# Streaming encoder layer on eight cores: the history strips' states in pairs of strips and halves of the channels, the first norm's gamma and beta scaled later, and a later turn for the residual rows

## The chip, the cores and the metric

The kernel runs on the eight cores of one Trainium2 chip. Each core computes its own share of the tokens and no data passes between cores. The metric is the device time of the slowest core in microseconds (us). TensorE, VectorE, ScalarE, GpSimd and SyncE are written PE, DVE, ACT, POOL and SP, as in the profile.

## The reference, cut to what matters

The reference is one layer over a prompt (4 x 4096 rows of 1024) and a sample group (32 x 64 rows). Half of the mixer's width is windowed attention, the other half a complex-diagonal state-space model:

```python
proj = x @ w_in                                  # q, k, v, u
_, _, hr, hi = associative_scan(combine, (a_re, a_im, bu_re, bu_im))   # h[t] = a*h[t-1] + B u[t], complex
y = Re(C h) + D u;  y = gelu(y);  y = y * sigmoid(y @ w_glu + b_glu)
h = layer_norm(ALPHA * x + concat(attention, y) @ w_out)  # "first norm": gamma ln1_g, beta ln1_b
y = layer_norm(ALPHA * h + (silu(h @ w_gate) * (h @ w_up)) @ w_down)
```

A core owns 2048 rows of the prompt and 256 rows of the sample group. To start the state-space model in the middle of a prompt it also runs the 2048 rows ahead of its own, of which only the projection `u` and the final state are wanted.

## The kernel before, in words

There are two parts with a barrier of all engines between them: `_front` (up to and with the first norm) and `_ffn` (gate, up, down and the second norm).

**Front.** Rows are worked in nine strips of 512 (the ninth, the sample strip, has 256). Strips 0 to 3 are the history. For a strip PE turns the normalised rows `xb` (transposes, L523), ACT moves them to `tT` with gain and bias (L883), and PE projects them (L541 for `u`). For a history strip `u` goes to `uprev`, 4 groups of 128 channels by 2048 columns, one group for each `ct`. Then `states` (L606) makes each chunk of 8 rows into one input of the recurrence: for each of 4 `ct` and 2 components, 8 rows `r` by 4 row groups `jj` of the array, so 256 matmuls with 32 rows of weights and 64 moving columns (the 64 chunks of the strip, read with a step of 8 elements). They write all four banks of the PSUM tile `BIG`, and the last one counts up `s_mm`. `states_turning(s, nxt)` weaves the transposes of strip `nxt` in between: groups 0 and 1, states of `ct` 0, group 2, states of `ct` 1, group 3, states of `ct` 2 and 3. `proj(nxt)` after it waits until ACT has moved group 3.

DVE takes the states up in `states_prev` (L1287). `rotate` (L1256) multiplies `BIG` by tables of cosine and sine (4 operations of 1024 elements, L1267), counts up `s_fr` (PE may write `BIG` again), and combines the products (2 operations of 1024). Two scans of 1040 elements (L1284) follow, then four products of 16 elements into `ht` and two sums of 16 into slot 0 of `M`, the start of the next strip. The last history strip also makes `Hc`, the carried state, by the factor `flag`. DVE's order there is: `states_prev(0)`, `ln0(4)` (the input norm's statistics of strip 4), `states_prev(1)`, `states_prev(2)`, `ln0(5)`, `states_prev(3)`. After `ln0(4)` POOL writes `xb` for strip 4 (L1557), which PE's next transposes need.

**FFN.** 2304 rows in three passes of 768. In a pass PE runs 22 steps `j`; each is two units (512 and 256 columns) of gate and up matmuls (L1788), 16 each. For a unit ACT computes SiLU into `sgq` (L1822), DVE multiplies it with the up half into `actT` (L1890), and PE may be three units ahead, as six PSUM banks hold gate and up. Units 0 to 2 have already been multiplied by PE at the end of the front (`ffn_early`). POOL loads the weights `wgu` of a step four steps ahead into four buffers; SP loads the down weights `wdn` in pass 0. Before all this ACT waits for four broadcast rows (`G1`, `B1`, `G2`, `B2` from `gbc`, semaphore `cg`) and scales `G1` and `B1` by ALPHA (L1813, L1814). These serve the residual rows only.

Then come the six row tiles `n` of a pass: PE makes 44 down matmuls (L1800) in two halves, DVE adds the residual (L1851) and frees the bank, takes statistics and, by way of POOL, makes the scale; ACT applies it, POOL multiplies and DVE adds (`y_add`). The residual rows of a tile, `r1q`, have four buffers: they are loaded by SP (`load_r`, L1730), scaled on ACT (`r_apply`, L1809), multiplied by `G1` on DVE (`r_mul`, L1842) and added `B1` on POOL (`r_add`, L1921). Tiles 0 to 3 of a pass are taken up during the steps 14 to 18. Tile n + 4 is loaded once DVE has used tile n, and each of the three engines takes it up at the end of its own work on tile n.

## Time and profile before

| what | us |
|---|---|
| median of 3 runs | 1117.91 |
| lowest and highest | 1102.24 and 1218.37 |
| the profiled execution | 1100.94 |
| span of its slowest core (2) | 1099.4 |
| spans of the eight cores | 1086.6 to 1099.4 |
| PE busy in the span | 933.8 (85%) |
| DVE busy in the span | 529.3 (48%) |

Times below are from one profiled execution, on the slowest core, counted from the start of its span. A row of the timeline merges equal instructions in sequence: start, length, engine, line, operation, out<-in, shapes, count, and in brackets the idle time of that engine ahead of it with what ended it. "issue" is time in which the engine waited for nothing that the profile shows.

### The profile page before, as it was taken

To read this page: it belongs to the slowest core of one execution; us is meant where nothing else is said; L and a number is where in the kernel's file an instruction comes from. 1 tells how busy PE (TensorE), PEld (TensorE's weight loads), DVE (VectorE), ACT (ScalarE), POOL (GpSimd) and SP (SyncE) were. 2 spreads that over 40 slices of the span, in tenths; PEclk is the share of its full clock that TensorE was granted. 3 is DMA by queue.
4 is the path that set the end of the run, shared out by engine and by line. 5 is a ranking of instruction groups with operands and counts; after the bars stand their busy time and mean duration, and the time that the engine had idled before them with its cause. 6 is when DMAs were issued, how large, how long until landed. Compare 5 with 4: busy or idle time off the path is not lost.

```text
span 1099.4 us, 22584 instructions; the slowest of 8 cores (1086.6 to 1099.4 us)
## 1 busy us (share of the span) xinstructions
PE 933.8 (85%) x8708; PEld 529.1 (48%) x8708; DVE 529.3 (48%) x930; ACT 372.7 (34%) x561; POOL 297.4 (27%) x259
## 2 busy tenths in 40 slices
PE   1588888789889888776639999899999989999986
PEld 0255554435445446444325565345556435655532
DVE  6999784656756747453212232442223343223254
ACT  5654435344465464443221231212122112113110
POOL 2278230430520510502001023421104322013142
PEclk9887787998998998895969999999999999999998
DMA  8945425633514223049158995208865414865011
GB/s 209 234 112 77 97 41 121 112 78 114 118 36 137 85 97 107 2 140 191 57 148 194 227 193 83 77 39 194 170 100 87 93 48 124 162 98 96 21 58 77
DMA packets 47352, 122.46 MB, mean 111 GB/s; under 512 B 8400, under 2 KB 20432, under 8 KB 47248
## 3 DMA queue, kind: packets, MB, share of 16 engines
q0 software_dynamic: 16592, 45.91, 26.8%
q1 hardware_dynamic: 30656, 75.10, 21.7%
q8 instruction: 72, 1.18, 0.4%
q14 instruction: 32, 0.26, 0.1%
HBM read 142.84 MB, written 30.10 MB: 157 GB/s over the span
## 4 chain that ended last, share of the span: by engine, by line
PE 66%; DVE 17%; issue 7%; ACT 3%; DMA 3%; POOL 2%; DVEq 1%; SPq 0%; POOLq 0%; ACTq 0%
PE BIG L1788 19%; PE d_down L1800 12%; PE ACC L1788 10%; PE ACC L734 6%; PE BIG L623 4%; PE ACC L545 3%; PE ACC L541 3%; DVE stats L1117 1%; PE ACC L705 1%; DVE M L1102 1%; DVE G L1284 1%; PE ACC L695 1%; DMA d_r1q<-z_sc 1%; PE ACC L736 1%; PE TP L523 1%
## 5 line engine op out<-in xcount | busy, mean ns | idle before, releaser
L1788 PE MATMUL BIG<-d_hT,d_wgu 128*128 128x256 bf16 (+1 forms) x1376 | 232.4, 327 | 23.7 <-DVE d_actT L1890 23.7
L1788 PEld LDWEIGHTS BIG<-d_hT,d_wgu 128*128 128x128 bf16 x1376 | 135.2, 98 | 113.9 <-issue 24.4
L1800 PE MATMUL d_down<-d_wdn,d_actT 128*128 128x512 bf16 x792 | 175.3, 384 | 9.0 <-DVE d_z L1851 9.0
L1890 DVE TENSOR_TENSOR d_actT<-BIG,d_sgq 128x512 bf16<-128x512 f32 (+1 forms) x88 | 49.0, 558 | 185.9 <-PE BIG L1788 156.8
L1800 PEld LDWEIGHTS d_down<-d_wdn,d_actT 128*128 128x128 bf16 x792 | 78.2, 99 | 105.0 <-issue 14.8
L1788 PE MATMUL ACC<-d_hT,d_wgu 128*128 128x256 bf16 (+1 forms) x688 | 118.0, 325 | 0.5 <-DVE d_actT L1890 0.5
L1915 POOL DMA_DIRECT2D d_wgu<-w_gate_up x62 | 33.2, 535 | 272.0 <-PE BIG L1788 189.2
L1822 ACT ACTIVATE d_sgq<-BIG 128x512 bf16<-128x512 f32 (+1 forms) x88 | 43.0, 490 | 170.9 <-PE BIG L1788 163.3
L541 PE MATMUL ACC<-tT,w_inb 128*128 128x512 bf16 (+1 forms) x288 | 76.0, 425 | 16.1 <-ACT sg L983 5.5
L1788 PEld LDWEIGHTS ACC<-d_hT,d_wgu 128*128 128x128 bf16 x688 | 67.2, 98 | 44.8 <-issue 1.0
L523 PE MATMUL TP<-identb,xb 128*128 128x128 bf16 x416 | 35.7, 239 | 45.0 <-ACT xb L854 30.9
L734 PE MATMUL ACC<-w_outb,catT 128*128 128x512 bf16 x288 | 68.2, 379 | 5.7 <-DVE Atok L1418 5.5
L1830 ACT ACTIVATE d_z<-d_z,d_nmr,d_rstd 128x1024 f32<-128x1024 f32 x17 | 21.1, 1241 | 146.7 <-DVE d_nmr L1863 146.7
L883 ACT ACTIVATE tT<-TP,gcol_t 128x512 bf16<-128x512 bf16 (+1 forms) x88 | 58.2, 739 | 19.5 <-PE TP L523 19.2
L1890 DVE TENSOR_TENSOR d_actT<-ACC,d_sgq 128x512 bf16<-128x512 f32 (+1 forms) x44 | 24.5, 558 | 77.6 <-PE ACC L1788 77.1
L1540 POOL TENSOR_TENSOR rstd<-rstd,mhalf 128x2 f32<-128x2 f32 x26 | 18.5, 711 | 160.3 <-DVE rstd L1123 160.3
L541 PEld LDWEIGHTS ACC<-tT,w_inb 128*128 128x128 bf16 x288 | 30.3, 109 | 58.2 <-issue 39.1
L523 PEld LDWEIGHTS TP<-identb,xb 128*128 128x128 bf16 x416 | 27.8, 107 | 51.9 <-issue 51.3
L1444 DVE TENSOR_TENSOR xr<-ACC,xr 128x512 f32<-128x512 f32 x36 | 24.9, 691 | 55.9 <-PE ACC L736 55.9
L1851 DVE TENSOR_TENSOR d_z<-d_down,d_r1q 128x512 f32<-128x512 f32 x36 | 24.7, 687 | 56.1 <-PE d_down L1800 55.8
L1921 POOL TENSOR_TENSOR d_r1q<-d_r1q,d_B 128x1024 f32<-128x1024 f32 x18 | 46.2, 2586 | 18.5 <-DVE d_r1q L1842 18.4
L1822 ACT ACTIVATE d_sgq<-ACC 128x512 bf16<-128x512 f32 (+1 forms) x44 | 21.6, 490 | 80.8 <-PE ACC L1788 80.1
(199 smaller groups left out, 1349.9 us busy)
## 6 DMA issues: line engine op xcount, KB each, us to landing
d_wgu<-w_gate_up POOLq DMA_DIRECT2D x66, 512.0 KB, 7.7
z_sc<-xr SPq DMA_DIRECT2D x18, 512.0 KB, 4.4
d_r1q<-z_sc SPq DMA_DIRECT2D x18, 512.0 KB, 12.4
xt<-xprev SPq DMA_DIRECT2D x16, 512.0 KB, 17.9
xt<-xmain SPq DMA_DIRECT2D x16, 512.0 KB, 6.2
xr<-xmain SPq DMA_DIRECT2D x16, 512.0 KB, 10.6
y_main<-d_yo SPq DMA_DIRECT2D x16, 512.0 KB, 2.7
wdn_bf<-w_down POOLq DMA_DIRECT2D x11, 512.0 KB, 11.0
```

The source lines that it names most:

```text
L523: ins = pe.transpose(out=bank[:, k2 * 512 + m * 128:k2 * 512 + (m + 1) * 128], in_=xb[:, m, kt * 128:(kt + 1) * 128], identity=identb[:])
L541: ins = pe.matmul(bank[:, 0:W], lhsT=w_inb[:, kt, c0:c0 + 128], rhs=tT[:, kt, 0:W], start=st, stop=sp_)
L545: ins = pe.matmul(bank[:, 0:W], lhsT=w_inb[:, kt, c0:c0 + 128], rhs=tT[:, kt, 0:W], start=st, stop=sp_)
L623: ins = pe.matmul(BIG[:, jj, col:col + nch], lhsT=Wst[jj * 32:(jj + 1) * 32, ct, T - 1 - r, comp, :], rhs=uc[jj * 32:(jj + 1) * 32, :, r], ...
L734: pe.matmul(out, lhsT=catT[:, kt, m * 128:(m + 1) * 128], rhs=w_outb[:, kt, h * 512:(h + 1) * 512], start=kt == 0, stop=False)
L883: ins = act.activation(out=dst[:, kt, 0:WID[s]], in_=bank[:, k2 * 512:k2 * 512 + WID[s]], func=AF.Identity, scale=gcol[:, gi, kt:kt + 1], ...
L1788: ins = pe.matmul(gu_bank(u, g)[:, 0:cn], lhsT=wgu[b][:, kt, g * 128:(g + 1) * 128], rhs=hT[p % 2][:, kt, c0:c0 + cn], start=kt == 0, stop ...
L1800: ins = pe.matmul(dnb[h][:], lhsT=actT[:, j, n * 128:(n + 1) * 128], rhs=wdn[:, j, h * 512:(h + 1) * 512], start=j == 0, stop=j == NJ - 1)
L1822: act.activation(out=sgq[u % 2][:, 0:cn], in_=gu_bank(u, 0)[:, 0:cn], func=AF.Silu).then_inc(si, 1)
L1890: dv.tensor_tensor(out=actT[:, j, c0:c0 + cn], in0=gu_bank(u, 1)[:, 0:cn], in1=sgq[u % 2][:, 0:cn], op=ALU.mult).then_inc(am, 1)
L1915: pl.dma_start(out=wgu[b][:].rearrange("p a b -> p (a b)"), in_=dr["w_gu"][q % NJ]).then_inc(w_in[b], 16)
L1921: pl.tensor_tensor(out=r1q[n % 4][:], in0=r1q[n % 4][:], in1=B1[:], op=ALU.add).then_inc(r_b, 1)
```

## The change

1. History states go by pairs of strips and halves of the channels. `states_pair(k)` takes strips 2P and 2P+1 (P = k // 2) and `ct` 2h and 2h+1 (h = k % 2). A matmul has 128 moving columns and there are 128 of them in a step instead of 256. There are still four steps at the same four places of PE's program, with four `s_mm` counts, but in `pair_turning` the transposes of group 3 now come last. DVE's `states_prev(k)` works on the same 2048 elements of state inputs per component and step, but in other pieces: 8 rotations of 512 elements instead of 4 of 1024, 4 scans of 520 instead of 2 of 1040, and the small operations on the carried state twice (8 wide, for the first and for the second strip of the pair) instead of once (16 wide), with their waits. Steps 2 and 3 begin with two small copies out of `Hc`, and the factor `flag` is applied in both.
2. ACT no longer waits for `cg` and scales `G1` and `B1` at the start of the FFN. It does so after step j = 8 of pass 0.
3. In the down stage ACT, DVE and POOL take up the residual rows of tile n + 3 at the end of their work on tile n (n at least 1 in the pass) instead of tile n + 4. The loads stay where they were.

```diff
-                        uc = chunks(u2[s % 2][:, ct, 0:WID[s]] if is_out(s) else uprev[:, ct, s * 512:(s + 1) * 512])
+                        uc = chunks(u2[s % 2][:, ct, 0:WID[s]])
...
+                def states_pair(k, parts=(0, 1)):
+                    P, half = k // 2, k % 2
+                    if parts[0] == 0:
+                        if k == 0:
+                            pe.wait_ge(tp_ev, TP_AT[("wst", 7)] + 1)
+                        for n in range(4):
+                            wait_acc_free(pe, ("proj", 2 * P + 1, n))
+                        if k > 0:
+                            pe.wait_ge(s_fr, k)
+                    for i in parts:
+                        ct = 2 * half + i
+                        uc = chunks(uprev[:, ct, P * 1024:(P + 1) * 1024])
+                        for comp in range(2):
+                            col = (i * 2 + comp) * 2 * NC
+                            for r in range(T):
+                                for jj in range(4):
+                                    ins = pe.matmul(BIG[:, jj, col:col + 2 * NC],
+                                                    lhsT=Wst[jj * 32:(jj + 1) * 32, ct, T - 1 - r, comp, :],
+                                                    rhs=uc[jj * 32:(jj + 1) * 32, :, r], start=r == 0, stop=r == T - 1,
+                                                    tile_position=(jj * 32, 0), skip_group_check=True)
+                        if i == 1:
+                            ins.then_inc(s_mm, 1)
...
+                def pair_turning(k, nxt):
+                    transposes("x", nxt, (0, 1))
+                    states_pair(k, (0,))
+                    transposes("x", nxt, (2,))
+                    states_pair(k, (1,))
+                    transposes("x", nxt, (3,))
...
-                states_turning(0, 2)
+                pair_turning(0, 2)
                 proj(2, range(4))
-                states_turning(1, 3)
+                pair_turning(1, 3)
                 proj(3, range(6))
-                states_turning(2, 4)
+                pair_turning(2, 4)
...
-                states(3)
+                states_pair(3)
...
+                def states_prev(k):
+                    P, half = k // 2, k % 2
+                    js = slice(8 * half, 8 * half + 8)
...
+                    for comp in range(2):
+                        if P > 0:
+                            own.did(dv.tensor_copy(out=pair_slots(M, comp, 0)[:, :, 0], in_=Hc[:, comp, js]))
+                    dv.wait_ge(s_mm, k + 1)
+                    for buf, tab in ((M, cosT), (G, sinT)):
+                        for comp in range(2):
+                            for q in range(2):
+                                ins = dv.tensor_tensor(out=pair_slots(buf, comp, q)[:, :, 1:NC + 1]...,
+                                    in0=S[:, :, comp, :, q, :], in1=tab[:, js, 1:NC + 1]..., op=ALU.mult)
...
+                    for q in range(2):
+                        for comp in range(2):
+                            own.did(dv.tensor_tensor_scan(out=G[:, comp, q * w:(q + 1) * w], ...))
+                        own.settle()
...
+                    if P == 1:
                         for comp in range(2):
-                            ts(Hc[:, comp], mslot(M, comp)[:, :, 0], flag[:, 0:1], ALU.mult)
+                            ts(Hc[:, comp, js], Hc[:, comp, js], flag[:, 0:1], ALU.mult)
```

ScalarE in the FFN, then VectorE, then GpSimd:

```diff
-                act.wait_ge(cg, 64)
-                act.mul(out=G1[:], in_=G1[:], mul=ALPHA)
-                act.mul(out=B1[:], in_=B1[:], mul=ALPHA).then_inc(a_g, 1)
...
+                        if p == 0 and j == 8:
+                            act.wait_ge(cg, 64)
+                            act.mul(out=G1[:], in_=G1[:], mul=ALPHA)
+                            act.mul(out=B1[:], in_=B1[:], mul=ALPHA).then_inc(a_g, 1)
...
-                        if n + 4 < (p + 1) * NTT:
-                            r_apply(n + 4)
+                        if p * NTT < n and n + 3 < (p + 1) * NTT:
+                            r_apply(n + 3)
...
-                        if n + 4 < NTT:
-                            r_mul(t0 + n + 4)
+                        if n >= 1 and n + 3 < NTT:
+                            r_mul(t0 + n + 3)
...
-                        if n + 4 < t0 + NTT:
-                            r_add(n + 4)
+                        if t0 < n and n + 3 < t0 + NTT:
+                            r_add(n + 3)
```

## Rows read from the trace of the kernel before

**Rows 1.** The page: chain by engine; down matmuls with their idle time and its releaser.

```profile
PE 66%; DVE 17%; issue 7%; ACT 3%; DMA 3%; POOL 2%; DVEq 1%; SPq 0%; POOLq 0%; ACTq 0%
...
L1800 PE MATMUL d_down<-d_wdn,d_actT 128*128 128x512 bf16 x792 | 175.3, 384 | 9.0 <-DVE d_z L1851 9.0
```

**Rows 2.** Windows: span, busy us per engine (count), granted clock, DMA share, GB/s.

```profile
545.00:569.00 24.00, 0.79 (x6) 0.43 (x4) 1.02 (x2) 6.02 (x9) 0.68 (x2) 0.50 0.61 153
569.00:676.00 107.00, 107.00 (x657) 64.67 (x655) 27.96 (x46) 24.51 (x45) 21.28 (x24) 0.99 0.83 177
```

**Rows 3.** Timeline of the FFN's start, several engines.

```profile
547.97 0.10 POOL L1917 MEMSET d_mhalf<- 128x1 f32 x1 [8.84 <-POOLq L208]
550.65 0.34 SPq L1754 DMA_DIRECT2D d_G<-gbc  x1
563.56 1.28 ACT L1813 ACT_TABLE_LOAD   x1 [17.18 <-DMA d_B<-gbc]
564.85 1.06 ACT L1813 ACTIVATE d_G<-d_G 128x1024 f32<-128x1024 f32 x1
566.76 0.85 ACT L1822 ACTIVATE d_sgq<-BIG 128x512 bf16<-128x512 f32 x2
568.47 6.83 PE L1788 MATMUL BIG<-d_hT,d_wgu 128*128 128x256 bf16 x32 [23.21 <-DVE d_actT L1890]
```

**Rows 4.** The tile d_wgu from 545 to 700: time of its loads.

```profile
DMA to landing us min/median/max: 5.5/8.7/10.7
```

**Rows 5.** The tile d_r1q from 550 to 680: loads and first use.

```profile
L1730 SPq DMA_DIRECT2D d_r1q<-z_sc x4: 426/590/701, 608.7 to 619.8; - x4
L1809 ACT ACTIVATE d_r1q<-d_r1q,nmr,rstd x4: 1230/1230/1230, 639.0 to 654.6; 128x1024 f32<-128x1024 f32 x4
DMA to landing us min/median/max: 10.3/15.5/19.5
```

**Rows 6.** Timeline of pass 0's down stage, several engines.

```profile
699.65 0.38 SPq L1730 DMA_DIRECT2D d_r1q<-z_sc  x1
704.11 1.24 ACT L1809 ACTIVATE d_r1q<-d_r1q,nmr,rstd 128x1024 f32<-128x1024 f32 x1 [4.80 <-DMA d_r1q<-z_sc]
705.45 1.23 DVE L1842 TENSOR_TENSOR d_r1q<-d_r1q,d_G 128x1024 f32<-128x1024 f32 x1 [6.30 <-ACT d_r1q L1809]
706.60 0.68 DVE L1851 TENSOR_TENSOR d_z<-d_down,d_r1q 128x512 f32<-128x512 f32 x1
```

**Rows 7.** Timeline of PE in the first and the last of three down stages.

```profile
707.42 30.34 PE L1800 MATMUL d_down<-d_wdn,d_actT 128*128 128x512 bf16 x132 [3.09 <-DVE d_z L1851]
...
1061.24 28.65 PE L1800 MATMUL d_down<-d_wdn,d_actT 128*128 128x512 bf16 x132 [3.05 <-DVE d_z L1851]
```

**Rows 8.** Windows, columns as in rows 2: just after the first down stage's wait.

```profile
708.00:711.40 3.40, 3.40 (x10) 1.22 (x8) 2.29 (x7) 0.31 (x1) 1.73 (x2) 0.51 0.02 5
```

**Rows 9.** Timeline of the history stage, PE, ACT and DVE.

```profile
77.60 3.88 PE L623 MATMUL BIG<-a_uprev,Wst 32*128 32x64 bf16 x128
77.77 1.45 ACT L883 ACTIVATE tT<-TP,gcol_t 128x512 bf16<-128x512 bf16 x2 [3.31 <-PE TP L523]
...
101.27 3.30 PE L623 MATMUL BIG<-a_uprev,Wst 32*128 32x64 bf16 x107 [3.22 <-issue]
...
112.68 2.34 DVE L1267 TENSOR_TENSOR G<-BIG,sinT 128x1024 f32<-128x1024 f32 x2
...
115.12 1.05 PE L523 MATMUL TP<-identb,xb 128*128 128x128 bf16 x16 [0.74 <-POOL xb L1557]
...
117.59 4.54 DVE L1284 TENSOR_TENSOR_SCAN G<-rho,M 128x1040 f32<-128x1040 f32 x2
...
122.24 0.19 DVE L1102 TENSOR_TENSOR ht<-G,cosT 128x16 f32<-128x16 f32 x1
...
122.38 1.91 PE L623 MATMUL BIG<-a_uprev,Wst 32*128 32x64 bf16 x60 [3.49 <-issue]
```

**Rows 10.** Timeline of PE in the sample strip's states.

```profile
485.23 2.98 PE L623 MATMUL BIG<-u,Wst 32*128 32x32 bf16 x187
```

More of the change, by code:

```diff
@@ L608, in states @@
                     if cts[0] == 0:
-                        if s == 0:
-                            pe.wait_ge(tp_ev, TP_AT[("wst", 7)] + 1)
                         for n in range(4):
@@ L614, in states @@
                             pe.wait_ge(at_ex, 2 * (row0(s) + TILES[s]))
-                        elif s > 0:
+                        else:
                             pe.wait_ge(s_fr, s)
                     for ct in cts:
-                        uc = chunks(u2[s % 2][:, ct, 0:WID[s]] if is_out(s) else uprev[:, ct, s * 512:(s + 1) * 512])
+                        uc = chunks(u2[s % 2][:, ct, 0:WID[s]])
                         for comp in range(2):
@@ L1260, in rotate @@
                         dv.wait_ge(hT_o, 16 * (s - NPREV - 1))
-                    if s >= NPREV:
-                        for comp in range(2):
-                            own.did(dv.tensor_copy(out=mslot(M, comp)[:, :, 0], in_=Hc[:, comp]))
+                    for comp in range(2):
+                        own.did(dv.tensor_copy(out=mslot(M, comp)[:, :, 0], in_=Hc[:, comp]))
                     dv.wait_ge(s_mm, s + 1)
@@ L1286, in scan, with pair_slots @@
                     own.settle()
-                def states_prev(s):
-                    rotate(s)
-                    scan(0, 16 * (NC + 1), rho[:].rearrange("p j s -> p (j s)"))
-                    g = [mslot(G, comp)[:, :, NC] for comp in range(2)]
-                    c, sn = cosT[:, :, NC], sinT[:, :, NC]
-                    tt(ht[:, 0], g[0], c, ALU.mult)
-                    tt(ht[:, 1], g[1], sn, ALU.mult)
-                    tt(ht[:, 2], g[1], c, ALU.mult)
-                    tt(ht[:, 3], g[0], sn, ALU.mult)
-                    own.settle()
-                    tt(mslot(M, 0)[:, :, 0], ht[:, 0], ht[:, 1], ALU.subtract)
-                    tt(mslot(M, 1)[:, :, 0], ht[:, 2], ht[:, 3], ALU.add)
-                    if s == NPREV - 1:
-                        own.settle()
+                def pair_slots(buf, comp, q):
+                    return mslot(buf, comp)[:, 8 * q:8 * q + 8]
@@ new lines, in states_prev @@
+                def states_prev(k):
+                    P, half = k // 2, k % 2
+                    js = slice(8 * half, 8 * half + 8)
+                    S = BIG[:].rearrange("p a (c b q n) -> p c b a q n", c=2, b=2, q=2)
+                    own.settle()
+                    for comp in range(2):
[5 more added lines that the diff above has]
+                            for q in range(2):
+                                ins = dv.tensor_tensor(
+                                    out=pair_slots(buf, comp, q)[:, :, 1:NC + 1].rearrange("p (c a) n -> p c a n", a=4),
+                                    in0=S[:, :, comp, :, q, :],
+                                    in1=tab[:, js, 1:NC + 1].rearrange("p (c a) n -> p c a n", a=4), op=ALU.mult)
+                                if buf is G and comp == 1 and q == 1:
+                                    ins.then_inc(s_fr, 1)
+                                else:
+                                    own.did(ins)
+                    own.settle()
+                    dv.wait_ge(s_fr, k + 1)
+                    for comp, op in ((0, ALU.add), (1, ALU.subtract)):
+                        tt(mslot(M, comp)[:, :, 1:NC + 1], mslot(M, comp)[:, :, 1:NC + 1],
+                           mslot(G, 1 - comp)[:, :, 1:NC + 1], op)
+                    own.settle()
+                    w = 8 * (NC + 1)
+                    table = rho[:].rearrange("p j s -> p (j s)")[:, half * w:(half + 1) * w]
+                    c, sn = cosT[:, js, NC], sinT[:, js, NC]
+                    for q in range(2):
+                        for comp in range(2):
+                            own.did(dv.tensor_tensor_scan(out=G[:, comp, q * w:(q + 1) * w], data0=table,
+                                                          data1=M[:, comp, q * w:(q + 1) * w], initial=0.0, op0=ALU.mult,
+                                                          op1=ALU.add))
+                        own.settle()
+                        g = [pair_slots(G, comp, q)[:, :, NC] for comp in range(2)]
+                        tt(ht[:, 0, 0:8], g[0], c, ALU.mult)
+                        tt(ht[:, 1, 0:8], g[1], sn, ALU.mult)
+                        tt(ht[:, 2, 0:8], g[1], c, ALU.mult)
+                        tt(ht[:, 3, 0:8], g[0], sn, ALU.mult)
+                        own.settle()
+                        for comp, op in ((0, ALU.subtract), (1, ALU.add)):
+                            dst = Hc[:, comp, js] if q else pair_slots(M, comp, 1)[:, :, 0]
+                            tt(dst, ht[:, 2 * comp, 0:8], ht[:, 2 * comp + 1, 0:8], op)
+                        own.settle()
+                    if P == 1:
```

## The prediction

> **What bounds the kernel now.** I read the chain of waits first. Two thirds of it are PE and 17% DVE [rows 1], so time is gained where PE stands still, or where PE's own work shrinks. The windows by stage come next. In pass 0 of the FFN PE is busy for all of 107.00 us at a granted clock of 0.99, so nothing is to be had there; in the 24 us ahead of it PE is busy for 0.79 us at 0.50 [rows 2]. The timeline of that stretch names the wait. The barrier is passed at 547.97 (POOL's first instruction); ACT stands until 563.56, when the last of the broadcast rows has landed; it loads its table, scales G1 and B1, and only its SiLU at 566.76 lets DVE make `actT` and PE go on at 568.47, after 23.21 us [rows 3]. Nothing that PE does there needs G1 or B1.
>
> The next place is the down stage: PE waits 9.0 us in all for DVE's `d_z` [rows 1], one wait in each pass, the first of 3.09 and the last of 3.05 us [rows 7]. Its cause is an order of instructions. The load for tile 5 is asked for at 699.65; ACT has tile 5's rows at 704.11, DVE multiplies them at 705.45, and only behind that, at 706.60, adds tile 2, whose down product had long been there [rows 6]. DVE stood 6.30 us in `r_mul(5)` [rows 6]. So a row that is needed three tiles later holds up the tile that PE waits for.
>
> Last the history stage, from 70 to 165 us. PE and the DVE-POOL side take turns there: PE waits 0.74 us for POOL's `xb` at 115.12, and twice stands over 3 us in the middle of a run of state matmuls with nothing to wait for ("issue", 3.22 and 3.49 us) [rows 9].
>
> **The start of the FFN.** From ACT's table load to PE's restart there are 568.47 - 563.56 = 4.91 us, of which the two scalings are 566.76 - 564.85 = 1.91 [rows 3]. Without the wait and the scalings ACT starts at the barrier: PE restarts at 547.97 + 4.91 - 1.91 = 550.97, which is 17.5 us earlier. The slow start after the idle time (the first 32 matmuls take 6.83 us, at clock 0.50 ahead of them [rows 2, 3]) is paid in either case, since PE still stands some 5 us. Nothing else becomes due sooner than it can be: G1 and B1 are used first by `r_mul(0)`, behind step 15. The scalings themselves, 1.91 us, now stand between the SiLU of units 17 and 18. PE may be three units ahead, a step takes it 107.00 us / 20.5 = 5.2 us [rows 2], and ACT is busy for 24.51 of 107 us there [rows 2], so they cost nothing; without that lead they would cost 1.9 us. Term: -17.5.
>
> **The transfers under it.** The four broadcast rows (12.9 us from 550.65 to 563.56 [rows 3]) now run beside pass 0's own loads, and DMA is already busy for 0.83 of that pass [rows 2]. Weights land in 8.7 us, at most 10.7 [rows 4], and are asked for three steps, 15.6 us, before use: 4.9 us to spare. The residual rows of tile 0 are asked for at 608.7, land at most 19.5 us later, at 628.2, and are used at 639.0 [rows 5]: 10.8 us to spare, though they go through SP's queue behind the broadcast rows. If all 12.9 us came on top of either, 12.9 - 4.9 = 8 us would be lost on weights and 2.1 on residual rows. I take 0, since the share of 0.83 leaves 18 us of the pass to catch up, and keep 0 to +8.
>
> **The later turn of the residual rows.** Tile 4's rows are now taken up behind tile 1's work and tile 5's behind tile 2's, some 9.5 us after the load was asked for at least, while a load lands in about 4.5 (699.65 to 704.11 [rows 6]). So DVE finds them ready, and its 1.23 us lies in the gap before the next half tile (44 matmuls of a tile take 28.65 / 3 = 9.55 us [rows 7]). Their first use, tile 4's add, is two tiles away; ACT's 1.24 us and POOL's add follow in that time. SP's queue keeps its order, and `y_add` stays ahead of `r_mul`, so stores go out no later. All 9.0 us of waiting go [rows 1]. The first stage's 132 matmuls behind the wait take 30.34 us, the last stage's 28.65 [rows 7]; the difference is a stretch in which the granted clock fell to 0.51 right after PE had stood [rows 8]. The second stage looks like the first (30.34). Without the wait both go: 2 x 1.69 = 3.4 us. Term: -12.4, with bounds -9.0 (the clock falls anyway) and -12.4.
>
> **The history's states, PE.** 128 matmuls with 64 columns take 3.88 us, 30.3 ns each [rows 9]; 187 with 32 columns take 2.98 us, 15.9 ns each [rows 10]. Time goes with the columns. One more doubling gives 15.9 + 3 x 14.4 = 59 ns for 128 columns, so a step takes 128 x 59 = 7.6 us instead of 256 x 30.3 = 7.8: no gain. Bounds: 30.3 ns (halved, -3.9 a step) and the double, 61 ns.
>
> The 32-column row also bears on a rule of the Trainium skill ("TensorE: Matmul & The Clock Gate", section "Wait — 56ns, not 53.3ns?"): start to start never drops below about 25 ns however few columns. By it a step of 256 would be near its floor, and half the instructions would save up to 3.2 us of it. The trace has 15.9 ns, below that floor, so the measurement decides.
>
> What does change is the order: the last transposes of strip `nxt` used to be followed by 128 state matmuls (3.88 us) while ACT moved them (1.45 us [rows 9]); now `proj` follows at once and waits. That is about 1.6 us at each of three turnings. Against it stand the "issue" waits, 3.22 and 3.49 us [rows 9]. They fall in the fastest run of instructions; in the new form instructions come at half the rate, so they may shrink. Unknown, between all and none; I take half.
>
> On this the Trainium skill ("Runtime: NRT & Kernel Launch", section "Instruction fetch mechanics") says that instructions come in blocks of 256 and that the crossing is mostly hidden. By it these waits would be no matter of fetching and would stay, and the history would cost 2 us more than I take. Whether they are fetching no row here shows.
>
> **The history's states, DVE.** Two rotations of 1024 take 2.34 us, 1.17 each; an operation of 512 elements with one operand in PSUM takes 0.68 [rows 9, 6]. Eight of these are 5.4 against 4.7: +0.8 at most. Two more scans and six more small operations at 0.19 each [rows 9] are +1.5 at most, for the 1040-wide pair (4.54) splits without more work. Together 0.8 to 2.3 a step; I take 1.5. Steps 1 to 3 lie beside PE's work (DVE waits for PE before each of them). Step 0 does not: `ln0(4)`, POOL's `xb` and PE's transposes at 115.12 are queued behind it, and that wait was already there (0.74 us). So +1.5 once. Only the third turning adds to it in full, since the first two end in that same wait: +1.5 + 1.6 - 3.49 / 2 = +1.3. Bounds: with no "issue" wait left -0.4, with all of them the first two turnings are 3.2 late, 2.5 beyond the 0.74 of that wait, so 2.5 + 1.6 = +4.1.
>
> **The sum.** 1100.94 (the profiled execution) - 17.5 - 12.4 + 1.3 = 1072.3, 2.6% less. That execution stands 1.5% below the median of the runs shown, 1117.91, and 0.1% below the lowest, 1102.24; the same spread above 1072 reaches 1088.
>
> **Rivals.** (1) The broadcast rows' transfers come due in pass 0: for it speaks the DMA share of 0.83, against it the room in rows 4 and 5. 1072 + 8 = 1080. (2) The down stage's wait only moves: POOL's or DVE's turn at tile 2 is now the crowded one, and of 12.4 us nothing is won; for it, both `y_add` and `r_mul` now stand behind one tile; against it, 9.55 us for about 6 us of work. 1085. (3) Wide state matmuls run concurrently in the four row groups and cost 30.3 ns: steps 2 and 3 gain 3.9 each, the first two are hidden behind `xb`: 1072 - 8 = 1064. Against it, rows 9 and 10. (4) The other side: matmuls with 128 columns at a step of 8 elements clash in the four row groups and cost far more than by the columns. 29 us over four steps of 128 are 57 ns more for each, 116 instead of 59; from there it decides, and at 160 ns the time is 1072 + 52 = 1124. Nothing in the rows shows more than proportional growth.
>
> **Chances.** My forecast 0.62, (1) 0.15, (2) 0.10, (3) 0.08, (4) 0.05. The range 1060 to 1092 holds (3), the forecast with its bounds and the spread of runs, (1) and (2). 2% (about what a measurement of this kernel can tell from no change) is 1079 against the profiled execution: the forecast and (3) lie below, though the forecast's bounds and the runs' spread put a fifth of it above; (1) and (2) lie at or above. Faster 0.62 x 0.85 + 0.08 + 0.25 x 0.3 = 0.68, slower 0.04, same 0.28.
>
> **What would show it.** PE's idle time at the FFN's start falls from 23 to 5 or 6 us and ACT's table load comes right behind the barrier. L1800's idle time for `d_z` is near 0 and its three runs take about 57 us each without a stretch at half the clock. Pass 0 stays at 107 us; a longer one, with PE waiting for `d_wgu` or ACT for `d_r1q`, is (1). State matmuls last 57 to 61 ns apart for 128 columns; at 30 it is (3), at over 100 (4). PE is at `proj(4)` at 129.5 plus or minus 3 us, and idles a little longer for `xb` before. The prediction is wrong if the gain at the barrier is under 14 us or the history takes over 5 us more.

## The result, and the profile after

| what | before | after |
|---|---|---|
| median of the comparison, us | 1110.08 | 1071.84 |
| lowest and highest of it | 1101.38 and 1218.37 | 1070.79 and 1075.04 |
| ratio, with its 95% interval | | 0.9733 [0.9696, 0.9769] |
| profiled execution, span of its slowest core | 1100.94, 1099.4 | 1070.79, 1069.3 |
| PE busy in that span | 933.8 (85%) | 935.3 (87%) |

The medians are of four runs each (before: the three of the table above and one more). The change makes the kernel 2.7% faster. PE's busy time is the same to 0.2%; what went is time in which it stood. In many executions one pair of neighbouring cores shows a mean granted clock of about 0.90 instead of 0.92 to 0.93 and spans 10 to 15 us longer, which the four runs of the changed kernel do not have and most of e1 to e3, e5 and e6 below do, so stages are compared mostly on cores without it.

The start of the FFN, on core 1, the slowest. Timeline, several engines (start, length, engine, line, operation; idle time ahead and what ended it in brackets):

```profile
547.82 0.10 POOL L1984 MEMSET d_mhalf<- 128x1 f32 x1 [8.91 <-POOLq L208]
547.88 1.28 ACT L1885 ACT_TABLE_LOAD   x1 [1.52 <-PEq L208]
549.17 0.87 ACT L1885 ACTIVATE d_sgq<-BIG 128x512 bf16<-128x512 f32 x2
550.24 0.35 SPq L1820 DMA_DIRECT2D d_G<-gbc  x1
550.90 7.51 PE L1854 MATMUL BIG<-d_hT,d_wgu 128*128 128x256 bf16 x32 [5.66 <-DVE d_actT L1957]
...
590.64 0.38 ACT L1885 ACTIVATE d_sgq<-ACC 128x256 bf16<-128x256 f32 x1 [2.00 <-PE ACC L1854]
590.92 1.05 ACT L1889 ACTIVATE d_G<-d_G 128x1024 f32<-128x1024 f32 x1
591.87 1.05 ACT L1890 ACTIVATE d_B<-d_B 128x1024 f32<-128x1024 f32 x1
593.24 0.60 ACT L1885 ACTIVATE d_sgq<-BIG 128x512 bf16<-128x512 f32 x1 [0.33 <-PE BIG L1854]
```

The barrier is where it was (547.82, [rows 3]: 547.97). PE restarts 3.08 us after it instead of 20.50, and its idle time there is 5.66 instead of 23.21. The scalings at 590.92 cost ACT 1.9 us of a gap that it had anyway: its next SiLU still waits 0.33 us for PE. Pass 0 and the first down stage, windows with the columns of [rows 2], and the down matmuls on the page and in PE's timeline:

```profile
551.00:658.00 107.00, 107.00 (x649) 64.27 (x649) 27.95 (x45) 26.36 (x47) 21.24 (x24) 0.98 0.92 207
658.00:720.00 62.00, 62.00 (x297) 28.79 (x296) 30.40 (x51) 9.69 (x9) 20.32 (x14) 1.00 0.23 68
```

```profile
L1866 PE MATMUL d_down<-d_wdn,d_actT 128*128 128x512 bf16 x792 | 171.4, 379 | 0.0
```

```profile
658.80 57.14 PE L1866 MATMUL d_down<-d_wdn,d_actT 128*128 128x512 bf16 x264
830.87 57.14 PE L1866 MATMUL d_down<-d_wdn,d_actT 128*128 128x512 bf16 x264
```

In pass 0 PE is busy for all of 107.00 us with 207 GB/s moved instead of 177. The down stage has no idle time (9.0 us before [rows 1]) and no stretch at half the clock: 171.4 instead of 175.3 us busy. The history stage, PE's timeline on core 1:

```profile
97.44 3.79 PE L645 MATMUL BIG<-a_uprev,Wst 32*128 32x128 bf16 x64
101.17 1.03 PE L523 MATMUL TP<-identb,xb 128*128 128x128 bf16 x8
104.10 9.07 PE L541 MATMUL ACC<-tT,w_inb 128*128 128x512 bf16 x32 [1.90 <-ACT tT L913]
...
116.60 1.05 PE L523 MATMUL TP<-identb,xb 128*128 128x128 bf16 x16 [2.00 <-POOL xb L1623]
117.59 3.79 PE L645 MATMUL BIG<-a_uprev,Wst 32*128 32x128 bf16 x64
121.32 1.04 PE L523 MATMUL TP<-identb,xb 128*128 128x128 bf16 x8
122.29 0.39 PE L645 MATMUL BIG<-a_uprev,Wst 32*128 32x128 bf16 x4
124.36 3.57 PE L645 MATMUL BIG<-a_uprev,Wst 32*128 32x128 bf16 x60 [1.68 <-issue]
127.86 1.04 PE L523 MATMUL TP<-identb,xb 128*128 128x128 bf16 x8
130.69 5.54 PE L541 MATMUL ACC<-tT,w_inb 128*128 128x512 bf16 x14 [1.80 <-ACT tT L913]
```

64 wide matmuls take 3.79 us, 59 ns each, the forecast figure. PE now waits 1.8 to 1.9 us for `tT` before each projection, and 2.00 us for `xb` at 116.60 instead of 0.74 at 115.12 [rows 9]. The "issue" waits nearly went. Over all history states, before (core 2), then after:

```profile
L623 PE MATMUL BIG<-a_uprev,Wst 32*128 32x64 bf16 x1024 | 32.6, 289 | 9.0 <-issue 8.8
L645 PE MATMUL BIG<-a_uprev,Wst 32*128 32x128 bf16 x512 | 30.4, 399 | 1.9 <-issue 1.7
```

By core they are 5.0 to 9.3 us before and 0 to 2.9 us after.

### The profile page after: what moved, and what is told of

Same layout as the page of the kernel before. It is cut to its first block and busy times, and to the rows that moved or that the text cites. A ratio compares the mean times of both kernels' runs of the same rounds, so it can differ in the third digit from the quotient of the medians.

```text
span 1069.3 us, 21629 instructions; the slowest of 8 cores (1062.0 to 1069.3 us)
## 1 busy us (share of the span) xinstructions
PE 935.3 (87%) x8196; PEld 519.8 (49%) x8196; DVE 536.1 (50%) x984; ACT 372.2 (35%) x561; POOL 294.4 (28%) x259
## 5 line engine op out<-in xcount | busy, mean ns | idle before, releaser
L1866 PE MATMUL d_down<-d_wdn,d_actT 128*128 128x512 bf16 x792 | 171.4, 379 | 0.0
L541 PE MATMUL ACC<-tT,w_inb 128*128 128x512 bf16 (+1 forms) x288 | 78.7, 435 | 18.8 <-ACT tT L913 7.3
L523 PE MATMUL TP<-identb,xb 128*128 128x128 bf16 x416 | 37.9, 249 | 44.6 <-ACT xb L884 29.8
L2010 POOL TENSOR_TENSOR d_yo<-d_z,d_G 128x1024 f32<-128x1024 f32 x17 | 40.0, 2352 | 30.5 <-ACT d_z L1897 30.5
```

The costliest lines, as they stand in the source:

```text
L523: ins = pe.transpose(out=bank[:, k2 * 512 + m * 128:k2 * 512 + (m + 1) * 128], in_=xb[:, m, kt * 128:(kt + 1) * 128], identity=identb[:])
L541: ins = pe.matmul(bank[:, 0:W], lhsT=w_inb[:, kt, c0:c0 + 128], rhs=tT[:, kt, 0:W], start=st, stop=sp_)
L1866: ins = pe.matmul(dnb[h][:], lhsT=actT[:, j, n * 128:(n + 1) * 128], rhs=wdn[:, j, h * 512:(h + 1) * 512], start=j == 0, stop=j == NJ - 1)
L2010: pl.tensor_tensor(out=yo[m][:], in0=z2[m][:], in1=G2[:], op=ALU.mult).then_inc(y_m, 1)
```

## The experiments

The theory: three edits, three places; -17.5 at the barrier, -12.4 in the down stage, about +1.3 in the history. Its rivals are those of the prediction. First each edit alone, and 2 and 3 together.

**e1_gamma**: the kernel before with the late scaling only.

```diff
-                act.wait_ge(cg, 64)
-                act.mul(out=G1[:], in_=G1[:], mul=ALPHA)
-                act.mul(out=B1[:], in_=B1[:], mul=ALPHA).then_inc(a_g, 1)
...
+                        if p == 0 and j == 8:
+                            act.wait_ge(cg, 64)
...
```

> The kernel before with the late scaling of G1 and B1 alone. My account: PE restarts 17.5 us sooner at the FFN's start (idle 5 to 6 us instead of 23) and pass 0 stays at 107 us, so 1100.9 - 17.5 = 1083, a ratio of 0.984. Rival (the broadcast rows' transfers come due in pass 0): pass 0 takes up to 8 us more, ratio 0.991.

**e2_resid**: the kernel before with the later turn of the residual rows only (`n + 3` for `n + 4` on ACT, DVE and POOL).

> The kernel before with the later turn of the residual rows alone. My account: the three waits of PE for d_z (9.0 us) go and with two of them the stretches at half the clock (3.4 us), 1088.5, a ratio of 0.989. Rival A: the clock falls anyway, -9.0, 0.992. Rival B: the wait only moves to the next tile, 1.000.

**e3_both**: the changed kernel with the history as before.

> The changed kernel with the history's states as before. My account: the two edits add up, 1100.9 - 29.9 = 1071, a ratio of 0.973, and within 3 us of the changed kernel: the new states are worth nothing. Rival (the new states carry part of the gain): this kernel is more than 4 us slower than the changed one, ratio above 0.977.

**e4_states**: the kernel before with the history pairs only.

> The kernel before with the history's states by pairs of strips alone. My account: no gain, -0.4 to +4 us, ratio 1.000 to 1.004: the state matmuls cost the same by the column, PE waits about 1.8 us for tT in each of three turnings, and in exchange loses most of its issue waits. Rival (halved instructions are worth something): at least 3 us faster, 0.997 or less.

Ratios to before: e1 0.9882 [0.9741, 1.0022], e2 0.9910 [0.9851, 0.9970], e3 0.9823 [0.9793, 0.9853], e4 1.0034 [0.9988, 1.0081]. The medians of e1 and e3 show less than expected (0.984, 0.973), and e3's ratio is even the one that its rival named (above 0.977). The cores decide: those of e3 at a clock of 0.93 span 1062.2 to 1069.0 us, those of after 1062.0 to 1069.3, so the new states carry none of the gain. One run of e1 took 1082.62, expected 1083, and e2's profiled one 1089.23, expected 1088.5. Sharper is the time from the barrier (POOL's first instruction) to the end of the span, which leaves out the front's differences between cores; the last column is the median of the eight cores of the profiled execution:

| kernel, core | barrier | span | from barrier to end | median of eight cores |
|---|---|---|---|---|
| before, 2 | 547.97 | 1099.4 | 551.4 | 548.7 |
| e4_states, 4 | 546.60 | 1094.3 | 547.7 | 546.7 |
| e1_gamma, 7 and 4 | 548.11, 543.24 | 1082.4, 1076.9 | 534.3, 533.7 | 534.4 |
| e2_resid, 4 and 1 | 549.48, 541.89 | 1087.5, 1077.0 | 538.0, 535.1 | 538.0 |
| e3_both, 2 and 4 | 547.26, 547.17 | 1069.0, 1068.9 | 521.7, 521.7 | 521.5 |
| after, 1 | 547.82 | 1069.3 | 521.5 | 521.0 |

On the cores named e1 against before is -17.1, e3 against e1 -12.0 to -12.6, and after against before -29.9. But core 2 of before is its longest: it waited longest for the broadcast rows. PE's idle time for `d_actT` in the whole kernel is 20.4 to 23.7 us by core in before and 6.2 to 6.3 in after, so the late scaling is worth 14 to 17.5 us, depending on when the rows land on a core. By the medians it is worth 14.3 us (before to e1) or 16.5 (e2 to e3), the later turn 10.7 (before to e2) or 12.9 (e1 to e3), both together 27.2, and after differs from e3 by 0.5. Each edit keeps its gain beside the other. The groups of e1 (core 7) and of e2 (core 4) show that each edit removes its own wait and leaves the other:

```profile
L1788 PE MATMUL BIG<-d_hT,d_wgu 128*128 128x256 bf16 (+1 forms) x1376 | 232.9, 328 | 6.2 <-DVE d_actT L1891 6.2
L1800 PE MATMUL d_down<-d_wdn,d_actT 128*128 128x512 bf16 x792 | 175.3, 384 | 8.9 <-DVE d_z L1852 8.9
```

```profile
L1788 PE MATMUL BIG<-d_hT,d_wgu 128*128 128x256 bf16 (+1 forms) x1376 | 233.0, 328 | 22.7 <-DVE d_actT L1890 22.7
L1800 PE MATMUL d_down<-d_wdn,d_actT 128*128 128x512 bf16 x792 | 171.4, 379 | 0.0
```

Rival 2 (the wait only moves) falls with the second pair. In e2's DVE timeline the row is taken up later and is nearly there, and the add stands right behind it:

```profile
701.58 2.34 DVE L1842 TENSOR_TENSOR d_r1q<-d_r1q,d_G 128x1024 f32<-128x1024 f32 x1 [1.40 <-ACT d_r1q L1809]
703.84 0.68 DVE L1851 TENSOR_TENSOR d_z<-d_down,d_r1q 128x512 f32<-128x512 f32 x1
```

What DVE waits for now is ACT's own 1.24 us on the row, not a load (6.30 us in [rows 6]). The product itself takes 2.34 us there instead of 1.23, which the room of 9.55 us a tile absorbs.

**e10_dma2**: the changed kernel with rival 1's suspect, the transfers under pass 0, doubled and put in front.

```diff
+                for k in range(2, 6):
+                    sp.dma_start(out=dr["junk"][k], in_=dr["gbc"][k]).then_inc(jk, 16)
```

> The changed kernel with four further copies of 512 KB between places in DRAM, queued on SP's queue ahead of the broadcast rows of gamma and beta at the start of the FFN: the transfers that the change has put beside pass 0 are doubled, and they stand ahead of pass 0's weights. My theory (taken at 0 in the prediction): pass 0 has room, its DMA share goes up and PE's 107 us stay; 1072, at most 1074. Rival 1 of the prediction (the transfers come due in pass 0, up to 8 us for 12.9 us of them): PE then waits for d_wgu, or ACT for d_r1q, and pass 0 gets 5 to 15 us longer: 1077 to 1087.

1080.53 us, ratio 0.9809 [0.9741, 0.9877]; from barrier to end 528.7 us on core 2 and up to 533.5 on the others, where after has 520.9 to 522.2, so 7 to 12 us more. My expectation missed and the rival's was met. Windows of pass 0, then PE's and ACT's timelines, core 2:

```profile
551.00:658.00 107.00, 100.43 (x602) 60.05 (x610) 30.88 (x42) 25.09 (x45) 19.36 (x23) 0.98 0.97 209
```

```profile
567.52 3.61 PE L1859 MATMUL BIG<-d_hT,d_wgu 128*128 128x512 bf16 x16 [2.92 <-DMA d_wgu<-w_gate_up]
631.51 6.65 PE L1859 MATMUL BIG<-d_hT,d_wgu 128*128 128x256 bf16 x32 [3.18 <-DVE d_actT L1962]
```

```profile
628.68 1.24 ACT L1880 ACTIVATE d_r1q<-d_r1q,nmr,rstd 128x1024 f32<-128x1024 f32 x1 [9.34 <-DMA d_r1q<-z_sc]
```

Both waits of the rival are there: PE for a weight, and ACT for the residual rows (asked for at 588.9, up to 41.0 us on their way), which holds up the SiLU behind them. The DMA share is 0.97. So the change fits, and with little left: it takes the share from 0.83 to 0.92, and four more copies of 512 KB ahead of pass 0's loads are too much. The prediction's "18 us of the pass to catch up" counted a share as if any of it could serve any load. That the place of the copies ahead of the loads due next is what hurts, and not only their amount, is likely but not shown: e10 changes both, and no run has the copies behind those loads.

**e11_gamma_j1**: the scaling at step 1 instead of step 8 (`j == 1`).

> The changed kernel with the scaling of gamma and beta at step 1 of pass 0 instead of step 8. The rows then land at about 563, while ACT comes to them at about 556. The theory is that the lead that ACT has (three units of 5.2 us less what it needs) covers a wait only as long as PE's banks last: ACT stands some 7 us, scales (1.9 us), and PE waits some 3 to 6 us for d_actT: 1075 to 1078, read from PE's idle time for d_actT (6.2 us in the changed kernel) going to 9 to 12. Rival: the wait costs nothing, since the rows land before ACT gets there, and 1072 stays.

1080.67 us in one run, 3 us above the range expected; from barrier to end 530.1 on core 3, 8.6 more than after (529.4 to 531.4 on six cores, 523.6 and 524.3 on cores 0 and 2). ACT's and PE's timelines there:

```profile
565.12 1.06 ACT L1889 ACTIVATE d_G<-d_G 128x1024 f32<-128x1024 f32 x1 [12.55 <-DMA d_B<-gbc]
```

```profile
568.72 3.57 PE L1854 MATMUL BIG<-d_hT,d_wgu 128*128 128x256 bf16 x16 [6.24 <-DVE d_actT L1957]
```

ACT stood 12.55 us, not 7: beside pass 0's loads the last row was there only at 565.12 (563.56 in [rows 3], where nothing else ran). PE's lead of three units hid 6 us of it. The other 2.4 of the 8.6 us fit the slower clock behind the wait (granted 0.96 in pass 0's window instead of 0.98, 2% of 107 us). The place of the wait is what makes the edit work.

Then the history, where the forecast had a number but no reason: why do 128 columns take 59 ns?

**e7_step1**: the state matmuls read columns that lie side by side; the history's states are thereby sums over other time steps.

```diff
-                        uc = chunks(uprev[:, ct, P * 1024:(P + 1) * 1024])
+                        uc = uprev[:, ct, P * 1024:(P + 1) * 1024].rearrange("p (r c) -> p c r", r=T)
```

> The changed kernel with the history's state matmuls reading 128 columns side by side instead of every eighth column (so the states are sums over other time steps; the count and sizes of the matmuls are the same). In the changed kernel 64 of them take 3.79 us, 59 ns each, whether the granted clock of the stretch is 0.6 or 1.0. Theory A: TensorE takes in the columns of one row group after another, 59 ns is what 128 columns take, and nothing changes: 3.8 us for 64. Theory B: the read at a step of 8 elements is what takes the time; side by side it is faster, 64 of them take 2 us or less, PE's part of the history shrinks by up to 14 us, though proj(4) moves by under 2 us since xb and DVE hold it.

**e8_rowgroup_outer**: the loop over the four row groups outside that over `r`.

```diff
-                            for r in range(T):
-                                for jj in range(4):
+                            for jj in range(4):
+                                for r in range(T):
```

> The changed kernel with the two inner loops of the history's state matmuls exchanged: eight matmuls of one row group come in succession, then the next group's, instead of the four groups in turn. The same matmuls and results. If the four row groups run beside each other at all, in the changed kernel (a round of four takes 227 ns, each matmul then up to 227 ns), the order matters and 64 of them take up to 14 us instead of 3.8, the kernel then up to 70 us more. If they run one after another (theory: time by the columns, 57 to 59 ns for 128), nothing changes: 3.8 us for 64 and 1072 us.

PE's timelines of e7 (core 4) and e8 (core 2):

```profile
94.16 1.23 PE L645 MATMUL BIG<-a_uprev,Wst 32*128 32x128 bf16 x64
...
116.48 1.87 PE L523 MATMUL TP<-identb,xb 128*128 128x128 bf16 x16 [7.18 <-POOL xb L1623]
...
123.43 1.79 PE L645 MATMUL BIG<-a_uprev,Wst 32*128 32x128 bf16 x60 [2.75 <-issue]
...
127.98 10.45 PE L541 MATMUL ACC<-tT,w_inb 128*128 128x512 bf16 x32 [1.79 <-ACT tT L913]
```

```profile
100.60 8.28 PE L645 MATMUL BIG<-a_uprev,Wst 32*128 32x128 bf16 x64
```

e7: theory A falls. 64 matmuls take 1.23 us, 19 ns each, or 1.79 for 60, 30 ns, at half the clock. e8: 8.28 us, 129 ns each, the kernel 1110.44. So the order of the row groups matters, also in the changed kernel: 59 ns a matmul in turn against 129 in succession, a factor of 2.2, and the groups do not simply run one after another. How much of that factor is matmuls beside each other is not separated: in e8 the weights of the next matmul also go to the row group that is at work, and no run has that without the rest. What sets 59 is the read at a step of 8 elements, whose time does not follow the clock (3.79 us per 64 in windows granted 0.56, 0.61 and 1.00). The Trainium skill ("SBUF — State Buffer", section "Door 1: The DMA port swizzle") has a mechanism that fits, an access that crosses to a new 16-byte line pays a penalty: eight elements of two bytes are such a line, one useful element in each. By the same paragraph a step of 8 such elements is still free; here it is not, and the measurement decides. The runs show the cost, 59 against 19 to 30 ns, not the lines.

e7 as a kernel, one run of 1069.01 us, gains little of the 18 us by which its state matmuls are shorter (12.6 against 30.4): PE waits 7.18 us for `xb` where it waited 2.00, and proj(4) is at 127.98 instead of 130.69 (medians of the eight cores: 128.6 and 130.5). Its six cores at a clock of 0.935 or more span 1055.5 to 1064.4 us against after's 1062.0 to 1069.3.

**e5_cover**: the last transposes ahead of the last 32 state matmuls. **e6_cover_ln**: the same, and DVE's `ln0(4)` between the rotations of step 0 and its add and scans.

```diff
                     transposes("x", nxt, (2,))
-                    states_pair(k, (1,))
+                    states_pair(k, (1,), (0,))
                     transposes("x", nxt, (3,))
+                    states_pair(k, (1,), (1,))
...
-                states_prev(0)
-                ln0(4)
+                states_prev(0, lambda: ln0(4))
```

> The changed kernel with one move in each of the three history turnings: the last transposes of the next strip's tile group go ahead of the last 32 state matmuls of the pair (1.9 us) instead of behind all 64, so that ACT's move of tT (1.45 us) has cover. My theory: the 1.80, 1.90 and 1.80 us that PE waits for tT ahead of proj(2), proj(3) and proj(4) vanish, but the state sums of step 0 are ready 1.0 us later, so DVE's ln0(4) and POOL's xb are too, and PE's wait of 2.00 us for xb at 116.6 grows by what the first two turnings gained: proj(4) starts 0.8 us earlier (1.8 at the third turning, less 1.0), about 129.9 instead of 130.7, and the kernel's time is 1071, not to be told from 1071.8. Rival: the wait is not for cover but for ACT's queue, which is busy with other work then; PE's waits stay at 1.8 us.

> The kernel of e5_cover, and DVE's ln0(4) moved from behind step 0 of the history to between its rotations and its add and scans, so that POOL's xb of strip 4 no longer waits for a whole step. My theory: xb is there some 9 us sooner, PE's wait of 2.00 us at 116.6 goes, and what holds the third turning is the end of step 1's rotations (116.9 us), which the state matmuls need (they started at 117.59): 0.6 us there, with the 1.8 us of the third turning 2.4 us: proj(4) at 128.3 us, kernel time 1069.5, ratio to the kernel before 0.971. Rival: another queue (POOL, or DVE's longer way to step 1's rotations) holds the turning at the same place, and only the 0.8 us of e5_cover are gained. A small gain like this is read from the rows, since the runs' spread is as large.

PE's timeline of e5 (core 2), then PE's and DVE's of e6 (core 5):

```profile
126.65 1.98 PE L645 MATMUL BIG<-a_uprev,Wst 32*128 32x128 bf16 x32
128.56 8.64 PE L541 MATMUL ACC<-tT,w_inb 128*128 128x512 bf16 x32
```

```profile
120.15 3.80 PE L645 MATMUL BIG<-a_uprev,Wst 32*128 32x128 bf16 x64 [7.40 <-DVE G L1335]
```

```profile
102.24 0.16 DVE L1159 SCALAR_TENSOR_TENSOR nmr<-mv,rstd 128x2 f32<-128x2 f32 x1 [4.51 <-POOL rstd L1608]
```

e5: the wait for `tT` is gone and proj(4) is at 128.56 on core 2, 2.1 us earlier than after's 130.69 and not 0.8. Part of the 2.1 is chance: this core had no "issue" wait there (1.68 in after). By the medians of the eight cores the gain is 1.7 (128.8 against 130.5), still about the whole wait. The 1.0 us of delay cost nothing, since DVE begins step 0 when its tables are done (86 us in e6's DVE timeline) and not when PE's sums are (80.5). The kernel, 1076.09 in two runs, can't be told from after by this. e6 missed: proj(4) at 129.64 instead of 128.3 (median 129.9, later than e5's). Its time, 1080.78, ratio 0.9789 [0.9702, 0.9875], says nothing of the edit: its cores at a clock of 0.93 span 1064.4 to 1067.1 us, within after's 1062.0 to 1069.3. `ln0(4)` needs POOL's `rstd`, which stands behind a run of POOL's setup work ending at 101.42; DVE stood 4.51 us for it inside step 0, and PE then waited 7.40 us for step 1's rotations. An early place helps only if all the queues of the round trip are free then.

**e9_rc_all**: `u` stored by position in the chunk, so that all state matmuls, and the convolution, read side by side.

```diff
+                    return (u2[s % 2][:, g[1], 0:W].rearrange("p (r c) -> p r c", r=T),
+                            bank[:, 0:W].rearrange("p (c r) -> p r c", r=T))
...
-                            pe.matmul(yv[:, :, l:T], lhsT=Kblk[:, ct, l, :], rhs=uc[:, :, 0:T - l], ...
+                            pe.matmul(bank[:, l * nch:W], lhsT=Kblk[:, ct, l, :],
+                                      rhs=u2[s % 2][:, ct, 0:W - l * nch], ...
...
-                        act.activation(out=yg[:, ct, 0:W], in_=y32[ct][:, 0:W], func=AF.Gelu)
+                        act.activation(out=chunks(yg[:, ct, 0:W]), in_=turned(y32[ct][:, 0:W]), func=AF.Gelu)
```

> The changed kernel with u stored by position in the chunk of eight instead of by time: ACT writes each strip of u so that the 64 (in a history pair 128) columns that a state matmul reads lie side by side, the convolution and its PSUM bank use the same order, and ACT's GELU turns back. Same results, same instructions. By e7_step1 a state matmul then takes 16 to 19 ns at the full clock, and a round of four 107 ns at half of it, instead of 57 to 59 (128 columns) and 29 (64). Expected: the history as in e7_step1, proj(4) at 128 instead of 130.7 (2.7 us, since POOL's xb and DVE's step hold it); in the strips behind it 1280 state matmuls of 64 columns take 16 ns instead of 29, 17 us of PE's time, of which, as PE is only 80% busy there, half to all shows; the convolution's 140 matmuls (24.6 us) read and write side by side too, at most 3 us less. Together 1060 us, between 1052 and 1068, ratio 0.962. Against it: ACT's moves of u (0.59 us) or its GELU become dearer by the turned access, up to double, 20 moves and 20 GELUs at 0.6 us, 24 us of ACT's time at most beside PE's work: then nothing or a loss of some microseconds.

1060.98 us (1057.54 to 1068.14), ratio 0.9605 [0.9548, 0.9662]: faster than both kernels. Groups of after, then of e9, core 1 each:

```profile
L621 PE MATMUL BIG<-u,Wst 32*128 32x64 bf16 (+1 forms) x1280 | 35.4, 278 | 2.5 <-issue 2.4
L727 PE MATMUL ACC<-Hb,Cmod 128*32 128x64 bf16 (+1 forms) x1280 | 24.7, 257 | 13.5 <-issue 8.2 <-DVE Hb L1454 4.8 <-DVE Hb L1386 0.5
L1003 ACT ACTIVATE yg<-y 128x512 bf16<-128x512 f32 (+1 forms) x20 | 11.3, 584 | 24.6 <-DVE y L1493 24.5
L923 ACT CAST u<-ACC 128x512 bf16<-128x512 f32 (+1 forms) x20 | 10.8, 542 | 26.3 <-PE ACC L541 26.2
```

```profile
L629 PE MATMUL BIG<-u,Wst 32*128 32x64 bf16 (+1 forms) x1280 | 13.1, 190 | 10.6 <-issue 10.5
L653 PE MATMUL BIG<-a_uprev,Wst 32*128 32x128 bf16 x512 | 12.1, 257 | 8.1 <-issue 8.1
L734 PE MATMUL ACC<-Hb,Cmod 128*32 128x64 bf16 (+1 forms) x1280 | 16.0, 205 | 11.6 <-issue 7.0 <-DVE Hb L1461 3.6 <-DVE Hb L1393 0.9
L1010 ACT ACTIVATE yg<-y 128x512 bf16<-128x512 f32 (+1 forms) x20 | 19.6, 1009 | 14.3 <-DVE y L1500 14.2
L930 ACT CAST u<-ACC 128x512 bf16<-128x512 f32 (+1 forms) x20 | 10.8, 540 | 22.3 <-PE ACC L549 22.2
```

State matmuls fall from 35.4 + 30.4 = 65.8 to 25.2 us of PE, the output matmuls (L734) from 24.7 to 16.0. The state matmuls of 64 columns take 10 ns and not the 16 that I had expected. Against that, "issue" waits of the states grow from 4.1 to 18.6 us. The barrier comes at 524.4 to 529.1 on six cores (after: 540.6 to 547.8), and these span 1045.4 to 1049.8 us; the other two, at a clock of 0.915, set the profiled 1066.6 us. The run changes the state matmuls, the convolution and the output matmuls together, so their shares of the gain are read from the groups, not tested. The turned read of PSUM costs ACT nothing (540 ns), that of SBUF in the GELU 1009 instead of 584.

**e12_rc_cover**: e9 with the cover at the third turning, and the GELU turning on its write instead of its read.

```diff
+                    transposes("x", nxt, (2, 3) if k == 2 else (2,))
...
+                        act.activation(out=yg[:, ct, 0:W].rearrange("p (c r) -> p r c", r=T),
+                                       in_=y32[ct][:, 0:W].rearrange("p (r c) -> p r c", r=T), func=AF.Gelu)
```

> The kernel of e9_rc_all with two more edits. At the third turning of the history the last transposes go ahead of the last 64 state matmuls (1.2 to 1.5 us by e9_rc_all), so that they cover ACT's move of tT: PE's 1.79 us ahead of proj(4) fall to under 0.7, proj(4) at 127.7 instead of 128.9. And ACT's GELU reads its rows in the order in which they lie and turns on the write: in e9_rc_all it read at a step of 64 elements of four bytes and took 1009 ns instead of 584. If the read was what cost, it is back at about 590 ns and PE's wait for yg at 1.0 instead of 2.5 us; if the turned write costs as much, it stays at 1000. Together 2.5 us at most: 1058 us, ratio 0.958, not to be told from e9_rc_all by the time alone, so read from the rows.

A loss against e9: 1075.09 us, ratio 0.9745 [0.9657, 0.9833]. ACT's group and PE's timeline (core 4):

```profile
L1011 ACT ACTIVATE yg<-y 128x512 bf16<-128x512 f32 (+1 forms) x20 | 43.4, 2451 | 7.9 <-DVE y L1502 7.9
```

```profile
124.40 3.40 PE L549 MATMUL ACC<-tT,w_inb 128*128 128x512 bf16 x15 [1.01 <-ACT tT L921]
```

The write of two-byte elements at a step of 8 costs 2451 ns, worse than either case I had allowed, and moves the barrier to 542.0 on core 0, so that all of e9's gain is gone: 541.2 to 546.7 on the six cores at a clock of 0.93 or more, as in after. The cover works, with 1.01 us of wait left instead of 1.79. proj(4) at 124.40 instead of 128.87 is more than that can give; on this core an "issue" wait was short as well (0.70 us against 2.89 on e9's core 1). The medians of the eight cores are 125.8 and 128.2. Both edits together cannot show what the cover alone would give for the kernel; e9 stays the best.

## Why the prediction held, and where its steps were off

- **Start of the FFN, -17.5.** Measured -17.1 (e1) against core 2 of before, from whose rows the term was worked out, and -14.3 to -16.5 by the medians of the cores: the mechanism is right, and the size is that of the core which waited longest. PE restarts 3.08 us behind the barrier (forecast 3.00). The first 32 matmuls take 7.51 us in after on core 1, 6.97 on core 4, and 6.83 before [rows 3], so the slow start was rightly taken as nearly equal. The scalings cost nothing.
- **Transfers, 0.** Right, for a weaker reason than given. Weights land in at most 11.0 us (10.7 [rows 4]), residual rows in at most 22.2 (19.5 [rows 5]), asked for at 591.8 and used at 622.1. Twice the load, put in front, costs 7 to 12 us (e10), so that the bound of +8 for the load as it is was ample.
- **Residual rows, -12.4.** Measured -12.0 to -12.9 (e3 against e1), -10.7 by the medians of before and e2. On core 2 it is 9.0 of idle time and 175.3 - 171.4 = 3.9 of slow clock, where 3.4 were taken; on other cores of before 8.1 to 8.8 and 2.2 to 3.9.
- **History, +1.3.** proj(4) is at 130.69; with the history as before 129.73 (e3, core 4), so +1.0; by the medians of the eight cores 130.5 against 129.1, both in e3 and in before, so +1.4. One core of after is far off, at 135.18. The parts: `xb` +1.5 as forecast (116.60 against 115.12), `tT` +1.8 against 1.6, "issue" 3.49 to 1.68, half as assumed, though by core it is anything from 0 to 2.93 in after. At the barrier it can't be seen, as cores of one kernel differ by 7 us there; e4 gives the whole kernel 1.0034 [0.9988, 1.0081].
- **"Issue" waits: half.** True of that one wait, too careful for the stage: in all history states 8.8 us became 1.7. In this stage they go with the rate of instructions: 6.9 to 9.6 us by core in e3 at 32 ns a matmul, 0 to 2.9 in after at 59, and 3.0 to 11.5 in e9 at 19 to 24. The rate is not all of it, as the 1280 state matmuls of the strips behind the history, at 28 ns each, have only 1.1 to 2.4 us of such waits in before and after. The cause stays open. The Trainium skill's "mostly hidden" ("Runtime: NRT & Kernel Launch", section "Instruction fetch mechanics") agrees with the rows at 59 ns and not with single waits of 2.5 to 4.0 us in the history of before, if fetching is what these are; that was not tried.
- **"Time goes with the columns."** The number was right, 59 ns, and rival 3's 30 ns did not come. But the reason behind it was wrong. The prediction let the four row groups run beside each other only if 128 columns cost 30.3 ns (rival 3), yet at 59 ns the order of the groups is worth a factor of 2.2 (e8). What makes it 59 is the step of the read: side by side it is 19 to 30 (e7). Rival 4's clash in the four groups was there all along, already in [rows 9], in proportion to the columns.

The sum was 1072.3, the median is 1071.84. An agreement to 0.5 us is closer than the terms are known: by the medians of the cores the two FFN edits are worth 27 and not 29.9 us. That the sum was made on the slowest core, which had the longest wait, and is compared with the slowest core's time, explains part of the match, and the rest is luck.

## What to carry to other kernels

Look first for what an engine waits for but does not need yet: one wait put eight steps later and one take-up a tile later gave 27 to 30 us together, and halving the number of 1024 matmuls gave none. Before moving a load under other loads, find which of them is due next, since a DMA share of 0.92 was free, and 0.97 with the additional copies in front cost 7 us or more. And where many small matmuls read at a step, lay the operand out so that they read side by side, and let the engine that reads PSUM do the turning.

## What the runs showed of the hardware

- A state matmul of 128 columns, 32 rows, 2-byte elements: at a step of 8 elements 129 ns in one row group, weight loads included, and 59 with four in turn, this at either clock; side by side, four in turn, 19 ns, and 27 to 30 at half the clock. Of 64 columns, four in turn: 28 ns at the step, 10 ns side by side (35.4 and 13.1 us for 1280). At the full clock a down matmul streams 512 columns in 28.65 / 132 = 217 ns [rows 7], so 128 columns at half of it would take 108 ns; four state matmuls took 4 x 26.7 = 107 in a window of 1.60 us of e7 granted 0.50, so by this estimate the four groups overlap in full there.
- ACT on 512 columns: reading PSUM at a step of 32 bytes 540 ns (542 without), reading SBUF at a step of 256 bytes 1009 (584 without), writing 2-byte elements to SBUF at a step of 16 bytes 2451.
- DVE and POOL took longer when both worked on SBUF at once; this is read from single rows, and no run varies it alone. In e6 POOL's four `xb` at 102.80 ran beside DVE's work on SBUF and took 8.64 us, DVE's pair of adds 3.12; in after, beside DVE's rotations out of PSUM, `xb` took 4.73, and the adds without `xb` beside them 2.36. The last row is of after:

```profile
102.80 8.64 POOL L1625 TENSOR_SCALAR xb<-xt,rstd,nmr 128x1024 bf16<-128x1024 f32 x4
```

```profile
111.62 4.73 POOL L1623 TENSOR_SCALAR xb<-xt,rstd,nmr 128x1024 bf16<-128x1024 f32 x4
```
